# Moving the filter network, the layer norm, the token mixing and the late modulation rounds of a hybrid encoder trunk

**Profiler page.** One profiled execution on the slowest core, in us unless ns is written; L12 is line 12 of the kernel. 1 busy time (PEld: TensorE's weight loads), 2 busy tenths in 40 slices (PEclk: granted clock), 3 DMA queues, 4 the chain that ended last, 5 costly groups with the idle time before them and its releaser, 6 DMA issues. The chain is left out here.

```text
span 4074.7 us, 97171 instructions
## 1 busy us (share of the span) xinstructions
PE 3435.6 (84%) x41792; PEld 2461.1 (60%) x41792; DVE 2096.6 (51%) x4027; ACT 1126.1 (28%) x2792; POOL 0.2 (0%) x4
## 2 busy tenths in 40 slices
PE   4978888888888777989987899487788998889978
PEld 3556766766776644666664555254477667676665
DVE  2254544544454325776773299723455545555542
ACT  2023333332333222333231111112133333333330
POOL 0000000000000000000000000000000000000000
PEclk9988999999999888999998899688899999999989
DMA  3021101111111130010101111021000000000003
GB/s 142 31 80 50 66 26 46 60 33 45 55 50 40 62 108 29 30 43 32 33 36 52 64 52 52 16 89 41 27 14 19 19 12 14 14 19 18 13 20 106
DMA packets 65826, 179.05 MB, mean 44 GB/s; under 512 B 9105, under 2 KB 22545, under 8 KB 65425
## 3 DMA queue, kind: packets, MB, share of 16 engines
q1 hardware_dynamic: 53472, 144.02, 10.5%
q10 hardware_dynamic: 11952, 29.04, 1.9%
HBM read 157.30 MB, written 15.73 MB: 42 GB/s over the span
## 5 line engine op out<-in xcount | busy, mean ns | idle before, releaser
L1632 DVE SCALAR_TENSOR_TENSOR RBF<-bank,ID 128x256 bf16<-128x256 f32 x480 | 192.8, 421 | 409.6 <-PE bank L615 400.7
L954 PE MATMUL bank<-BY,W 128*128 128x384 f32 x1024 | 345.9, 498 | 48.0 <-DVEq L1709 35.2
L813 PE MATMUL bank<-BH,W 128*128 128x384 f32 x1024 | 342.8, 490 | 6.9 <-ACT HZ L1218 6.6
L954 PEld LDWEIGHTS bank<-BY,W 128*128 128x128 f32 x1024 | 196.7, 194 | 181.8 <-DVEq L1709 35.9
L813 PEld LDWEIGHTS bank<-BH,W 128*128 128x128 f32 x1024 | 191.8, 192 | 137.0 <-issue 16.7
L954 PE MATMUL bank<-BX,W 128*128 128x384 f32 x640 | 220.4, 500 | 61.4 <-DVE BX L1955 61.0
L1040 PE MATMUL bank<-BH,W 128*128 128x384 f32 x768 | 250.7, 490 | 15.8 <-DMA W<-in_cf_w_in 15.8
L1678 DVE SCALAR_TENSOR_TENSOR CACC<-CU,CV,CACC 128x798 f32<-128x798 f32 x232 | 224.1, 1041 | 0.0
L735 PE MATMUL bank<-BH,W 128*128 128x384 f32 x512 | 214.3, 549 | 8.9 <-DVE BH L1955 8.9
L1040 PEld LDWEIGHTS bank<-BH,W 128*128 128x128 f32 x768 | 147.2, 192 | 119.8 <-DMA W<-in_cf_w_in 16.9
L954 PEld LDWEIGHTS bank<-BX,W 128*128 128x128 f32 x640 | 121.3, 194 | 160.5 <-issue 67.6
(11 more groups left out here) (273 smaller groups left out, 6378.5 us busy)
## 6 DMA issues: line engine op xcount, KB each, us to landing
W<-in_mod_w SPq DMA_DIRECT2D x96, 512.0 KB, 3.6
W<-in_rw_w_in SPq DMA_DIRECT2D x68, 512.0 KB, 3.9
W<-in_hy_w_in SPq DMA_DIRECT2D x32, 512.0 KB, 6.8
x_scratch<-BX ACTq DMA_DIRECT2D x32, 384.0 KB, 4.2
W<-in_cf_w_in SPq DMA_DIRECT2D x24, 512.0 KB, 3.5
W<-in_rw_w_out SPq DMA_DIRECT2D x16, 512.0 KB, 4.2
W<-in_hy_w_out SPq DMA_DIRECT2D x8, 512.0 KB, 3.8
W<-in_cf_w_out SPq DMA_DIRECT2D x8, 512.0 KB, 4.2
```

The source lines that it names most:

```text
L813: mm = pe.matmul(pj(h), W[:, s, k, :], BH[:, k, tok(h)], start=(k == 0), stop=(k == KT - 1))
L954: mm = pe.matmul(pj(h), lhs(k), rhs(k, h), start=(k == 0), stop=(k == nk - 1))
L1632: v.scalar_tensor_tensor(RBF[:, d, :, :], xout(d), -1.0, bc(ID2[:, 1 if r < NBF else 0, :], GC), ALU.mult, ALU.add).then_inc(ir_ready, 1)
```

**Starting point.**

| | us |
|---|---|
| median of three runs | 4082.78 (4078.05 to 4083.08) |
| the profiled execution | 4076.46, span 4074.7 |
| TensorE, VectorE, ScalarE busy | 3435.6, 2096.6, 1126.1 |

**Task.**

```
shift, scale, gate = split(silu(c) @ mod_w[i] + mod_b[i])
hn = rmsnorm(x) * (1 + scale) + shift
x  = x + gate * mixer(hn)
# RWKV-7: xx = mean of the two neighbour tokens - h
proj = h @ w_in + xx @ (w_in * mu)       # r, k, v, gate, decay lora, rate lora
# Hyena: three sine layers on positions make the filters
z = sin(freq * (z @ w + b));  filters = (z @ f_w_out) * window
# Conformer: u = depthwise_conv(a * sigmoid(b)), 31 taps
u = silu(layernorm(u));  out = (u * silu(g)) @ w_out
```

**Change tried.**

- RWKV front: h tile by tile over both token halves, each followed on ScalarE by a copy scaled by 1 - mu into BZ1, later BZ2; neighbour sums in two groups of four tiles, and VectorE adds mu/2 of them to the copies. Ten products in a row: decay lora (BZ1), eight gate tiles (BZ2), rate lora (BZ1 again); xx and the inputs of rate lora, r and k are mixed, four tiles at a time, between the gate's VectorE steps; v after.
- The two late modulation rounds: their products stand on TensorE before the ten, their copies on ScalarE after the fifth tile's scaled copy and after the last, their weights on SP before the projection's.
- Filter network: its constants are loaded when the first RWKV layer's output projection begins; its products follow column tiles 0, 3 and 5, VectorE's part is split over two columns, the sines stand after columns 2, 4 and 6. The other Hyena constants are loaded during that projection. x tiles are read there into HX in place of TW.
- Conformer: SP waits for the layer before in place of h. Channel means are accumulated within the loop, two rounds behind.
- Layer norm by token halves: subtraction in four pieces, variance as 1-column sums, spread by a diagonal product as in the RMS norms; scale by the root, then shift and gate; the gate's 1/4 goes into the modulation.

The diff's core; what is taken out is told above.

```diff
+FRONT = (32,) + tuple(range(24, 32)) + (33,)
...
+MX = sb("MX", [P, 4, KT])
...
+own("BEHIND", [P, 2 * P + 2 * T + NV_RW + 5])
+BZ1, BZ2 = own("BZ1", [P, KT, T]), own("BZ2", [P, KT, T])
+MPW = own("MPW", [P, 4 * P])
...
-XOUT = (TW, HZ, CACC)
+XOUT = (HX[:, :, 0, :], HZ, CACC)
...
-HY_CONST = ((ID, "idm"), (FWD, "hfwd"), (INV, "hinv"), (HZ[:, 0, :], "hz"), (HWF, "hwf"), (HB, "hb"), (HTW, "htw"), (HVA, "hyv"))
+HY_MLP = ((HZ[:, 0, :], "hz"), (HWF, "hwf"), (HB, "hb"))
+HY_CONST = ((ID, "idm"), (FWD, "hfwd"), (INV, "hinv"), (HTW, "htw"), (HVA, "hyv"))
...
-            if first and s == 0:
-                sp.wait_ge(h_ready, 2 * KT * (NRM[l] + 1))
-                for dst, src in HY_CONST:
-                    sp.dma_start(dst[:], a[src]).then_inc(hyc_ready, 16)
-                filt(j)
...
+    for dst, src in HY_CONST:
+        sp.dma_start(dst[:], a[src]).then_inc(hyc_ready, 16)
+    filt(0)
...
+        if between:
+            between()
...
-            tiles((l, "gate"), 2, lambda i, s: cols(win, i * 4 + (24 + s)))
-            tiles((l, "lora"), 1, lambda i, s: cols(win, 32 + s))
             if with_mods(l):
                 tiles("gates", MOD_REST, lambda i, s: cols(a["mod_w"][l], i * 4 + (MOD_FIRST * 4 + s)), MOD_FIRST)
+            base = plan[(l, "front")][1]
+            for t in range(10):
+                load(t % 4, cols(win, FRONT[t]), free[t % 4] if t < 4 else (pj_full[1], base + t - 3))
+            for s, t in enumerate((8, 9, 6, 7)):
+                free[s] = (pj_full[1], base + t + 1)
...
-            sp.wait_ge(h_ready, 2 * KT * (NRM[l] + 1))
+            sp.wait_ge(y_ready, NRM[l] * KT)
...
+        def mlp_constants():
+            sp.wait_ge(y_ready, (NRM[l] + 1) * KT)
+            for dst, src in HY_MLP:
+                sp.dma_start(dst[:], a[src]).then_inc(hym_ready, 16)
+        tiles((l, "out"), 2, lambda i, s: cols(wout, i * 4 + s), None, mlp_constants if before_hyena(l) else None)
...
+def pe_mlp(pe, i):
+    if i:
+        pe.wait_ge(mlp_sin, i)
+    else:
+        pe.wait_ge(hym_ready, 16 * len(HY_MLP))
+    for b, (n0, nt, ln) in enumerate(NTL):
+        mm = pe.matmul(NB[b][:, 0:ln], HWF[:, i, :], HZ[:, i % 2, n0 * P:n0 * P + ln], start=True, stop=True)
+    mm.then_inc(mlp_full, 1)
...
+            if not chain:
+                pe.wait_ge(mlp_sin, 3)
+                pe.wait_ge(xn_ready, 2 * KT * (NRM[l] + 1))
...
+            if with_mods(l):
+                for i in range(MOD_REST):
+                    pe.wait_ge(mod_free, MOD_FIRST + 1)
+                    for s in range(4):
+                        weights("gates", s, i)
+                        mod_partial(pe, SQB, s * P, s).then_inc(w_used[s], 1)
+                    for s in range(4):
+                        pe.wait_ge(w_used[s], MOD_FIRST + i + 1)
+                    pe.sem_inc(mod_part, 1)
+                    pe.wait_ge(mod_copy, MOD_FIRST + i + 1)
+                    for s in range(4):
+                        o = 8 * i + 2 * s
+                        mm = pe.matmul(IV[:, o:o + 2], MPW[:, s * P:(s + 1) * P], SEL[:, :], start=True, stop=True)
+                    mm.then_inc(mod_sel, 1)
+            base = plan[(l, "front")][1]
...
-            if with_mods(l):
-                mod_rounds("gates", MOD_FIRST, MOD_REST)
+            for t in range(10):
+                s, src = t % 4, BZ1 if t in (0, 9) else BZ2
+                pe.wait_ge(w_ready[s], (plan[(l, "front")][0][s] + t // 4 + 1) * 16)
+                done(product(base + t, lambda k: W[:, s, k, :], lambda k, h: src[:, k, tok(h)], KT,
+                             lerped({0: 0, 1: 1, 9: 2}[t]) if t in (0, 1, 9) else None), s)
...
+            def means(k):
+                pe.wait_ge(cf_conv, k + 1)
+                for h in range(2):
+                    mm = pe.matmul((SQB, YB)[h][:, 0:HALF], MEAN, BD[:, k, tok(h)], start=(k == 0), stop=(k == KT - 1))
+                    if k == KT - 1:
+                        mm.then_inc(ln_mean, 1)
...
+                    if s == 0 and j >= 2:
+                        means(j - 2)
+            means(KT - 2)
+            means(KT - 1)
+                for k in range(KT):
+                    pe.wait_ge(ln_sq, h * KT + k + 1)
+                    for c in range(3):
+                        t = h * HALF + c * P
+                        mm = pe.matmul(SC[h][:, c:c + 1], SQ[:, k % 2, t:t + P], MEAN[:, 0:1], start=(k == 0 and c == 0),
+                                       stop=(k == KT - 1 and c == 2))
+                    mm.then_inc(ln_r, 1)
+            for h in range(2):
+                pe.wait_ge(ln_dg, h + 1)
+                pe.matmul((SQB, YB)[h][:, 0:HALF], MEAN, SQ[:, 0, tok(h)], start=True, stop=True).then_inc(ln_full, 1)
...
+                if before_hyena(l) and i * 4 + s in (0, 3, 5):
+                    pe_mlp(pe, (0, 3, 5).index(i * 4 + s))
...
+        if before_hyena(l) and j in (2, 4, 6):
+            i = j // 2 - 1
+            act.wait_ge(mlp_arg, i + 1)
+            act.activation(HZ[:, (i + 1) % 2, :], HZ[:, (i + 1) % 2, :], ACT.Sin).then_inc(mlp_sin, 1)
+            if i == 2:
+                act.activation(RN[:, 0, 0:1], EPSV[:, 0:1], ACT.Sqrt)
...
+            if l % 3 == 0:
+                for k in range(KT + 1):
+                    for h in range(2 if k < KT else 0):
+                        act.wait_ge(xn_ready, n * 2 * KT + 2 * k + h + 1)
+                        for t0, t1, st in (((0, HALF, 0),) if h == 0 else ((HALF, LP, 0), (LP, T, 1))):
+                            ins = act.activation(BH[:, k, t0:t1], BD[:, k, t0:t1], ACT.Identity, scale=GS[:, k, st:st + 1],
+                                                 bias=MOD[:, l * 24 + k, st:st + 1])
+                        ins.then_inc(h_ready, 1)
+                    if k:
+                        act.wait_ge(h_ready, n * 2 * KT + 2 * k)
+                        act.activation(BZ1[:, k - 1, :], BH[:, k - 1, :], ACT.Copy, scale=MX[:, 0, k - 1:k]).then_inc(t_ready, 1)
+                    if k == 5 and with_mods(l):
+                        mod_copies(MOD_FIRST)
+                for k in range(KT):
+                    act.activation(BZ2[:, k, :], BH[:, k, :], ACT.Copy, scale=MX[:, 1, k:k + 1]).then_inc(t_ready, 1)
+                if with_mods(l):
+                    mod_copies(MOD_FIRST + 1)
+                return
...
+            act.activation(RN[:, 0, 0:1], EPSV[:, 2:3], ACT.Sqrt)
             for h in range(2):
+                for k in range(KT):
+                    act.wait_ge(ln_c, h * 2 + k // 4 + 1)
+                    if k >= 2:
+                        act.wait_ge(ln_r, h * KT + k - 1)
+                    act.activation(SQ[:, k % 2, tok(h)], BD[:, k, tok(h)], ACT.Square).then_inc(ln_sq, 1)
+                act.wait_ge(ln_r, (h + 1) * KT)
+                act.activation(RN[:, h, :], SC[h][:, 0:3], ACT.Sqrt, bias=EPSV[:, 2:3]).then_inc(ln_rt, 1)
+            for h in range(2):
+                for k in range(KT):
+                    act.wait_ge(ln_t, h * KT + k + 1)
+                    if k >= 2:
+                        act.wait_ge(ln_j, h * KT + k - 1)
+                    act.activation(CACC[:, k % 2, tok(h)], BD[:, k, tok(h)], ACT.Tanh, scale=0.5, bias=CLB[:, k:k + 1]).then_inc(cf_tanh, 1)
...
+def dve_mlp(v, C, i, part):
+    z, r = HZ[:, (i + 1) % 2, :], RS[:, :]
+    if part == 0:
+        v.wait_ge(mlp_full, i + 1)
+        for b, (n0, nt, ln) in enumerate(NTL):
+            t = C.mark(v.tensor_scalar(z[:, n0 * P:n0 * P + ln], NB[b][:, 0:ln], HB[:, i:i + 1], HB[:, 3 + i:4 + i], ALU.add, ALU.mult))
+        C.wait(t)
+        C.link(v.tensor_scalar(r, z, float(1 / (2 * np.pi)), magic, ALU.mult, ALU.add))
+        C.link(v.tensor_scalar(r, r, magic, None, ALU.subtract))
+    else:
+        C.link(v.scalar_tensor_tensor(z, r, -two_pi_hi, z, ALU.mult, ALU.add))
+        C.link(v.scalar_tensor_tensor(z, r, -two_pi_lo, z, ALU.mult, ALU.add))
+        C.link(v.tensor_scalar(z, z, 3.1415925, -3.1415925, ALU.min, ALU.max))
+        v.sem_inc(mlp_arg, 1)
...
+        if before_hyena(l):
+            if j == 0:
+                C.link(v.memset(HU[:, :, :], 0.0))
+            elif j < 7:
+                dve_mlp(v, C, (j - 1) // 2, (j - 1) % 2)
...
+    def joined(k, h):
+        v.wait_ge(cf_tanh, KT * 2 + h * KT + k + 1)
+        v.scalar_tensor_tensor(BY[:, k, tok(h)], CACC[:, k % 2, tok(h)], 1.0, BY[:, k, tok(h)], ALU.add, ALU.mult).then_inc(ln_j, 1)
+        if h:
+            v.wait_ge(ln_j, KT + k + 1)
+            v.sem_inc(y_ready, 1)
+    v.wait_ge(ln_mean, 2)
...
+        for i in range(2):
+            x = BD[:, i * 4:i * 4 + 4, tok(h)]
+            v.tensor_tensor(x, x, bc(mb[h][:, 0:HALF], 4), ALU.subtract).then_inc(ln_c, 1)
...
+        v.wait_ge(ln_rt, h + 1)
+        C.link(v.reciprocal(RN[:, h, :], RN[:, h, :]))
...
+        v.wait_ge(ln_full, h + 1)
+        for k in range(KT):
+            x, y = BD[:, k, tok(h)], BY[:, k, tok(h)]
```

(98 more changed lines are left out.)

154 lines of the change are left out of this document (30 added, 124 removed).

**After the run.** Faster: a run takes 2.7% less time than it did.

The changed kernel takes 3973.22 us (median of four runs, 3971.5 to 3980.65) against 4082.93 us of the kernel before (median of four as well): a ratio of 0.9734, with an interval of 0.9715 to 0.9752. It is 110 us faster where 140 were forecast, and lies 5 us above the range. Its profiled execution took 3973.26 us, its span is 3971.5.

A forecast was written before the change was run, and what follows sets the result against it. TensorE was taken as the bound, so gains come only where it stands still or runs slowly. Terms 33 + 33 + 45 + 15.7 + 10 = 136.7 off 4076.46 give 3939.8, plus 3.5: 3943 us, range 3926 to 3968.

The forecast's parts named there:

- The eight long pair loops aren't touched: Premise on the long loops: the change leaves them alone, so the sum has no term for them.
- if the pair loops changed their length: Sign named in advance that would show the prediction wrong, looked for in the changed profile; no size given.
- First RWKV layer: Front up to the pair part's first lora product: ten products in a row from 105.4, gain 33 us (28 to 38).
- at 1.2 GHz: First layer's first front product: runs partly at this lower clock, 17 records in 8.49 us, 13.4 us in all.
- Second RWKV layer: Front without modulation rounds, the mixing itself being the path: first lora product at 2898.4 instead of 2931.2, gain 33 us.
- Hyena start: Constants and filter network move into the output projection before, so the projection follows h: gain 45 us (38 to 49).
- the stall for the window: Hyena's first projection: TensorE waits for its bank while ScalarE makes the window, one stall near 2 us.
- Conformer and layer norm: Conformer weights no longer wait for h, gain 15.7 us (12 to 16); layer norm by halves, 10 (7 to 20).
- (a): Rival on squares as 1-column products: they run at a faster pace than the 1.28 us forecast; chance 0.15.
- (c): Rival at Hyena: TensorE stands before a sine or the window starts later, half of 45 lost, 3965 us; chance 0.08.
- (b): Rival at the RWKV fronts: a tighter mixing; chance 0.15.
- (d): Rival at the RWKV fronts: slow front products; chance 0.02.

The follow-up runs named there:

- Experiments 3 and 4: Changed kernel with VectorE's pair-loop heads placed at 216 (first layer) and 223 (last), then at 217 and 222: 3963.81 and 3955.49 us, one execution each.
- experiment 1: Changed kernel with VectorE's last-layer pair loop begun at the first place of a 256-instruction block: 3944.92 us, ratio 0.9666.
- experiment 5: Changed kernel with VectorE's pair loops of both RWKV layers and its Hyena loop each begun at a block's first place: 3923.15 us, ratio 0.9603.
- experiment 10: Changed kernel with loops left where they are and one instruction added at the top of each pair-loop turn: 3922.58 us, ratio 0.961.
- experiment 2: Kernel before the change with only VectorE's last-layer pair loop put at place 239 of a block: 4111.65 us, ratio 1.0067.

**Why the prediction was wrong, point by point.**

**The step that failed** is the sentence "The eight long pair loops aren't touched", and behind it a sum in which only edited stages could change. The loops' instructions are untouched; their place in VectorE's list isn't, and in the last layer that cost 29.7 us. The prediction's own list of what would show it wrong had it: "if the pair loops changed their length". The row that could have warned me stood in the trace of before: the 19.2 us of "issue" at L1605, in the first layer's six turns and in none of the last layer's, two nearly equal loops of which one pays and one doesn't. I passed over it since idle time of VectorE isn't on TensorE's account by itself.

Experiments 3 and 4 place the limit at the end of the second block, 512, to the instruction: with the heads at 216 and 222 the waits are 0.8 and 0.7 us at most, one place later six turns lose 4.4 and 4.3 us each. Counted like that, a loop of 290 instructions lies in two blocks for most places of its head, and in three for the places from 223 on; the runs have it at 0 and 222 without the stall, at 223 and 239 with it.

**First RWKV layer, 33 forecast, 35.2 found.** The rows that answer to the earlier trace rows:

```profile
103.19 1.87 PE L1045 MATMUL bank<-SEL,MPW 128*128 128x2 f32 x8 [7.08 <-ACT MPW L1381]
...
104.92 105.09 PE L978 MATMUL bank<-BZ,W 128*128 128x384 f32 x320
```

ScalarE ended its chain at 103.1 (forecast 103.4), the first product started at 104.92 (105.4), the scaled copies took 0.84 each in the row of eight (0.82). The sum has the first product partly "at 1.2 GHz": no run shows a clock in GHz. What they show is a granted clock of 0.67 for the 17 records in 8.49 us of the earlier trace rows (2791.7 to 2800.3 before), and of 0.85 from 104.9 to 116.0 in the changed kernel, where 30 records ran in 11.1 us. The tenth product ended at 210 (211.5), and the wait for the small weights was 2.43 us (2.8):

```profile
210.62 2.85 PE L755 MATMUL bank<-BH,W 128*128 128x384 f32 x8 [0.60 <-ACTq L1450]
...
215.90 1.14 PE L554 MATMUL bank<-TW,W 64*128 64x256 f32 x8 [2.43 <-DMA W<-in_rw_a]
```

**Second RWKV layer, 33 forecast, 33.2 found** (a stage that starts at the Conformer's output projection; the earlier trace rows). The first product started 13.3 us after the normalisation and waited once for the second four tiles, as the steps have it:

```profile
2664.86 7.52 DVE L2030 TENSOR_TENSOR BD<-BX,bank 128x384 f32<-128x384 f32 x16 [2.14 <-PE bank L1019]
...
2678.11 4.70 PE L978 MATMUL bank<-BZ,W 128*128 128x384 f32 x8 [13.28 <-DVE BZ L2049]
...
2687.21 33.01 PE L978 MATMUL bank<-BZ,W 128*128 128x384 f32 x94 [4.41 <-DVE BZ L2049]
```

**Hyena start, 45 forecast, 43 found, of which 41.3 arrived**. The network's first round in the output projection:

```profile
1382.59 1.45 PE L828 MATMUL bank<-HZ,HWF 128*128 128x512 f32 x4
```

and the start of the layer:

```profile
1473.42 5.48 PE L843 MATMUL bank<-BH,W 128*128 128x384 f32 x16 [0.26 <-ACT BH L1429]
...
1481.96 5.40 PE L843 MATMUL bank<-BH,W 128*128 128x384 f32 x16 [0.30 <-ACT BH L1429]
...
1485.78 3.78 ACT L1317 ACTIVATE BX<-HDE,HTW 128x512 f32<-128x512 f32 x6
...
1490.64 12.25 PE L843 MATMUL bank<-BH,W 128*128 128x384 f32 x32 [3.29 <-ACT HX L1278]
```

The three rounds cost 3.7 us (3.8). The projection follows h by 0.26 us, and the stall for the window on ScalarE is there, 3.29 us where the steps give some 2. The third group of the first tile ends at 1502.9, 1579.1 before: 76.2, less the 33.2 that the changed kernel was ahead at the output projection before it (1403.00 - 1369.80), is 43. Then 1.7 go in the first tile: twelve records took 4.54 us, at a granted clock of 0.62, that took 2.86 before.

**Conformer and layer norm, 15.7 + 10 forecast, 25.9 found**. The first products start at 2220.48 after 0.26 us of waiting, 15.5 gained; the end of the last convolution is 16.8 earlier, so the means did hide. From there to the output projection it is 57.1 us in place of 66.2, 9.1 gained:

```profile
2514.56 10.40 PE L1090 MATMUL bank<-K,SQ 128*128 128x1 f32 x48 [2.47 <-ACT SQ L1472]
...
2525.73 10.40 PE L1090 MATMUL bank<-K,SQ 128*128 128x1 f32 x48 [0.76 <-ACT SQ L1472]
...
2566.20 22.40 PE L978 MATMUL bank<-BY,W 128*128 128x384 f32 x64 [27.07 <-DVEq L1788]
```

48 records in 10.40 us are 0.217 each, the pace of the kernel's start, with a granted clock of 0.50 from 2510 to 2567. Squares at the faster pace, (a) of the chances, are out for this shape: squares of one column stood back to back for 10 us, twice, and stayed at 0.217 us a record, where the output projection's took 0.117.

**Rivals.** (c), half the Hyena gain lost, would have given 3965, near the result, and it didn't happen, nor did (b), a tighter mixing, as the fronts gained 35.2 and 33.2 us: the time is nearly right for (c) and the cause isn't. For (d), slow front products, the twenty ran at full clock but for the start of each front: the granted clock is 1.00 from 120 to 210 and 0.99 from 2690 to 2776. None of my cases had a loss outside the edited stages, so the range ended 5 us too low.

**What to carry to other kernels.**

Before forecasting an edit, look at the first instruction of each loop for idle time that nothing ends, and count the engine's instructions in the loop and ahead of it: an edit far ahead moves the loop's place in that list, and the place alone was worth 28 us here (experiment 1). When an untouched loop of an edited kernel changes its length, compare one turn of it line by line before looking for a cause in the edit. The long loops were cheap to protect here, by placing their heads (3923.15 us, experiment 5) or by one instruction in each turn (3922.58 us, experiment 10), and two kernels are only comparable once both are protected: 131 to 136 us for this change, not the 110 that were measured.

**What the runs showed of the hardware.**

A turn of VectorE's pair loop that reaches into a third block of 256 instructions of its list stalled for 3.2 us ahead of the next turn's first copy (19.4 us in six turns, experiment 2; the changed kernel's twelve took 39.1, 3.3 each), and for 4.3 to 4.4 us on average when only one instruction lay there (experiments 3 and 4); with TensorE waiting behind it, a turn of the last layer was 2.6 to 5.8 us longer than before, and in the turn shown the products after the wait ran at a granted clock of 0.53. Traffic on the page's queue of kind "instruction" goes with these stalls: 0.83 MB in the changed kernel, 0.58 MB with the last layer's loop in place (experiment 1), which gives some 42 KB for each of its six stalled turns (an estimate from these two), and 0.27 MB with all loops in place. One instruction more at the top of each turn of the pair loops, left where they are, took away both their stall (waits of at most 0.8 us; 3922.58 against 3923.15 us with the loops in place) and most of that traffic (0.34 MB). And a stall of the same length, 3.3 us, cost nothing in the Hyena loop: that stage took 751.8 us with one stall and 751.3 with two.
